# One decoder layer on eight cores: three small operations of the prior tiles change engines

## The chip, the cores and the metric

The kernel runs on the 8 cores of one Trainium2 chip. All cores run the same program on their own share of the tokens, and there is no communication between them. The metric is the device time of the slowest core, in microseconds (us). Each core has a matmul engine (TensorE, PE in the profile, with its weight loads as PEld), VectorE (DVE), ScalarE (ACT), GpSimd (POOL) and a queue that issues transfers (SyncE, SP).

## The reference, cut to what matters

One layer: RMSNorm, one combined projection, then two groups of heads side by side. Group A is a gated linear recurrence (GLA), group B a sliding-window attention. Then come the output projection, a SwiGLU and a per-layer gate. The part that the change touches is the recurrence over the prompt:

```python
hn  = rmsnorm(x, w_pre_mix)
z   = hn @ w_in                                   # k_g and the low-rank input of the gate among its columns
log_a = log_sigmoid(lr_g @ gla_gate_up + gla_gate_b) / 16
S_t = diag(a_t) S_{t-1} + k_t^T v_t               # token by token, o_t = q_t S_t
```

A core owns 256 prompt tokens. Instead of receiving the state from its neighbour it computes the state before its own tokens itself: it goes back over the 14 tiles of 128 tokens before them (zeros where there are none). For each prior tile it needs the keys, the decay from each token to the end of the tile and of all later prior tiles, and the sum of squares of each token, for its norm. log_sigmoid(g) is computed as min(g, 0) - ln(1 + exp(-|g|)).

## The kernel before, in words

Numbers are fp32, and a matmul in full precision is made of three: each operand is split into a large half (rounded to a shorter mantissa) and a small half (the rest). ScalarE writes the large half by a Copy, and another engine subtracts it from the original and gets the small half.

All engines walk the same hand-written list `ORDER`, and each executes the items that concern it, in the order of the list. Every engine's queue is in order, and waits on semaphores stand between instructions. So an item placed early in the list can hold everything behind it on its engine. SyncE issues its transfers in this order too.

The first part of the list is a loop over j = 0 to 16 that pipelines the prior tiles (tile i enters at j = i - 2 and leaves at j = i + 3), with the core's own projection units (24 or more matmuls on one 512 KB block of weights) and the windowed attention of its own tokens between. For a prior tile i:

- `p1load(i)` and `p1loadk(i)` (SP): transfer the tile once channel-major (`xt_raw`, three buffers) and once token-major (`xk_raw`, two buffers). `p1loadk(i)` waits for the squares of tile i-2, since they free its buffer; it stands in the queue of all transfers of the loop.
- `p1x(i)`: ScalarE splits `xt_raw` into `xth` (line 1093); GpSimd subtracts and gives `xtl` (line 979).
- `p1a(i)` (PE, line 1869): 24 matmuls of `xth`, `xtl` with the key and gate columns `klh`, `kll`.
- `p1sq(i)`: VectorE squares `xk_raw` and sums over the channels into `ss` (line 1443). `p1rs` (for two tiles): ScalarE Ln and Exp (1086, 1088), VectorE five tiny operations to `rs1` (1449 to 1457).
- `p1lr(i)`, `p1b(i)`: ScalarE copies the 16 gate columns, scaled by `rs1`, to `lr_s` (1098); PE transposes them (1875); ScalarE copies to `lr_t` (1103).
- `p1c(i)`: PE makes the gate logits in PSUM (1878); VectorE copies them to `la` (1466) and makes -|g| in `soft` (1468).
- `p1l(i)`: ScalarE Exp and Ln on `soft` (1106, 1108). `p1la(i)`: VectorE makes `la` (1471).
- `p1d(i)`: PE makes the sums of decays (1882, 1885); GpSimd keeps their running sum (929, 934); ScalarE takes the exponential from PSUM (1111); VectorE multiplies (rs2 at 1475, `kt` at 1478).

In iteration j the list holds, in this order: the loads of tile j+3, `p1x(j+2)`, `p1lr(j)`, `p1b(j-1)`, `p1c(j-2)`, `p1d(j-3)`, the units of this iteration with their splits (`wh` on ScalarE at 1004, `wl` on VectorE at 1372), `p1l(j-2)`, `p1sq(j+2)`, `p1la(j-2)`, a step of the windowed attention, `p1a(j+1)`, in odd iterations `p1rs`, and another attention step. Iteration 0 also squares and averages the core's own tokens. Iteration 1 takes the root of that mean (`root("X")`: ScalarE 1064, 1066, VectorE 1415 to 1420), normalises and splits the own tokens (`xn` 1425, `xh` 1078, `xl` 1434), and only then can the first unit run. In the attention steps VectorE adds the distances to the scores (`sc`, 1568), GpSimd normalises the probabilities (two operations at 921, one for each half of `sc`), PE transposes them (1994), and ScalarE copies the transposes out (1205). The second part of the list reads the prior tiles again (`xk`), and makes the state; its first transfer waits for the last `kt`.

## Time and profile before

| | before |
|---|---|
| median of 3 runs | 554.31 us (554.17 to 555.36) |
| profiled execution, its time | 553.93 us |
| profiled execution, span of the slowest core (core 5) | 552.1 us |
| spans of the eight cores | 547.6 to 552.1 us |
| busy: PE, DVE, ACT, POOL | 89%, 68%, 49%, 19% of the span |

The span goes from the first to the last instruction of a core; 1.8 us of the time lie around it. Busy shares are means over stages that have different limits: the loop over the prior tiles takes the first 178 us, the second pass over them some 80 us, and the feed-forward part and the rest is a nearly gapless stream of matmuls.

### The profile page before, as it was taken

How to read it: one execution, taken by the hardware profiler on the slowest of the kernel's cores; microseconds unless marked ns; L12 is line 12 of the kernel's file. 1: busy time of each engine (PE TensorE's matmuls, PEld its weight loads, DVE VectorE, ACT ScalarE, POOL GpSimd, SP SyncE). 2: the span in 40 equal slices, each digit the busy share in tenths (PEclk: the TensorE clock that was granted, in tenths of full speed). 3: DMA queues.
4: the chain of work that ended last, by engine and by line, in shares of the span. 5: the costliest groups of instructions: out<-in, count | busy, mean ns of one | idle time of the engine just before them, and what ended most of it. 6: DMA issues, size and time to landing. Idle time of an engine off the chain costs nothing.

```text
span 552.1 us, 9494 instructions; the slowest of 8 cores (547.6 to 552.1 us)
## 1 busy us (share of the span) xinstructions
PE 490.4 (89%) x3728; PEld 456.0 (83%) x3728; DVE 377.5 (68%) x635; ACT 272.2 (49%) x532; POOL 102.7 (19%) x102
## 2 busy tenths in 40 slices
PE   1879998969998697885899599999999999999797
PEld 1677887966896597885899399999999999999697
DVE  3578888887975849899693876666666654344684
ACT  4345465644555566341567464444444444444561
POOL 0311242445241404373010200000000000101200
PEclk9979999999999999997999979999999999999989
DMA  7998654433312443240366125555555555555331
GB/s 208 285 289 233 192 193 174 167 115 132 136 40 80 124 123 96 81 144 31 110 151 218 42 80 188 188 171 180 188 190 172 175 191 188 174 173 191 114 107 50
DMA packets 28732, 83.98 MB, mean 152 GB/s; under 512 B 4112, under 2 KB 7024, under 8 KB 28688
## 3 DMA queue, kind: packets, MB, share of 16 engines
q1 hardware_dynamic: 28688, 83.39, 46.8%
q8 instruction: 29, 0.48, 0.3%
q14 instruction: 15, 0.12, 0.1%
HBM read 82.02 MB, written 1.47 MB: 151 GB/s over the span
## 4 chain that ended last, share of the span: by engine, by line
PE 71%; DVE 16%; DMA 5%; ACT 4%; issue 3%; SPq 0%; DVEq 0%; ACTq 0%
PE ps L1821 51%; PE ps L1869 5%; PE ps L1901 3%; DMA xk<-in_x_tok 2%; DVE mix L1425 2%; DMA xt_raw<-in_x_ch 2%; DVE xkl L1484 2%; PE ps L1792 1%; DMA kl_raw<-in_w_kl 1%; PE ps L1878 1%; DVE tok_stat L1475 1%; PE ps L1838 1%; PE ps L1882 1%; DVE qd L1542 1%; PE ps L1923 1%
## 5 line engine op out<-in xcount | busy, mean ns | idle before, releaser
L1821 PE MATMUL ps<-xh,wh 128*128 128x264 f32 (+1 forms) x624 | 183.6, 294 | 8.5 <-DVE xl L1434 8.4
L1372 DVE TENSOR_TENSOR wl<-w_raw,wh 128x1024 fp32r<-128x1024 f32 x106 | 132.3, 1251 | 76.0 <-ACT wh L1004 75.6
L1821 PE MATMUL ps<-xl,wh 128*128 128x264 f32 (+1 forms) x624 | 180.2, 289 | 0.0
L1821 PE MATMUL ps<-xh,wl 128*128 128x264 f32 (+1 forms) x624 | 180.0, 288 | 0.0
L1004 ACT ACTIVATE wh<-w_raw 128x1024 fp32r<-128x1024 f32 x106 | 111.3, 1051 | 36.4 <-PE ps L1821 22.1
L1821 PEld LDWEIGHTS ps<-xh,wh 128*128 128x128 f32 x624 | 120.0, 192 | 11.0 <-issue 8.8
L1821 PEld LDWEIGHTS ps<-xl,wh 128*128 128x128 f32 x624 | 120.0, 192 | 0.3
L1821 PEld LDWEIGHTS ps<-xh,wl 128*128 128x128 f32 x624 | 119.5, 191 | 0.0
L979 POOL TENSOR_TENSOR xtl<-xt_raw,xth 128x1024 fp32r<-128x1024 f32 x13 | 32.3, 2483 | 97.6 <-ACT xth L1093 97.6
L1821 PE MATMUL ps<-gh,wh 128*128 128x264 f32 x176 | 50.1, 285 | 0.0
L1821 PE MATMUL ps<-gh,wl 128*128 128x264 f32 x176 | 50.0, 284 | 0.0
L1821 PE MATMUL ps<-gl,wh 128*128 128x264 f32 x176 | 49.9, 284 | 0.0
L1869 PE MATMUL ps<-klh,xth 128*128 128x272 f32 x112 | 35.8, 320 | 12.8 <-DVE xtl L1731 11.9
L1901 PE MATMUL ps<-kth,xkh 128*128 128x256 f32 x112 | 34.5, 308 | 8.6 <-DVE ktl L1488 6.4
L947 POOL TENSOR_TENSOR ssq<-ssq,sq 128x264 f32<-128x264 f32 x6 | 4.5, 758 | 192.5 <-ACT sq L1053 192.5
L1869 PEld LDWEIGHTS ps<-klh,xth 128*128 128x128 f32 x112 | 23.3, 208 | 15.6 <-issue 13.0
L1869 PE MATMUL ps<-klh,xtl 128*128 128x272 f32 x112 | 34.5, 308 | 0.0
L1869 PE MATMUL ps<-kll,xth 128*128 128x272 f32 x112 | 34.4, 307 | 0.0
L1484 DVE TENSOR_TENSOR xkl<-xk,xkh 128x512 fp32r<-128x512 f32 x28 | 24.0, 865 | 13.8 <-ACT xkh L1117 13.7
L1821 PEld LDWEIGHTS ps<-gh,wl 128*128 128x128 f32 x176 | 33.2, 188 | 0.0
L1821 PEld LDWEIGHTS ps<-gl,wh 128*128 128x128 f32 x176 | 33.1, 188 | 0.0
L1821 PEld LDWEIGHTS ps<-gh,wh 128*128 128x128 f32 x176 | 33.1, 188 | 0.0
(244 smaller groups left out, 865.9 us busy)
## 6 DMA issues: line engine op xcount, KB each, us to landing
w_raw<-in_w SPq DMA_DIRECT2D x106, 512.0 KB, 3.6
xk_raw<-in_x_tok SPq DMA_DIRECT2D x14, 512.0 KB, 6.1
xk<-in_x_tok SPq DMA_DIRECT2D x28, 256.0 KB, 2.8
xt_raw<-in_x_ch SPq DMA_DIRECT2D x13, 512.0 KB, 5.3
x<-in_x SPq DMA_DIRECT2D x2, 784.0 KB, 11.7
kl_raw<-in_w_kl SPq DMA_DIRECT2D x2, 544.0 KB, 7.9
out_y<-x SPq DMA_DIRECT2D x8, 132.0 KB, 1.8
xt_raw<-in_x_ch SPq DMA_DIRECT2D x2, 256.0 KB, 8.4
```

The lines of the kernel that those rows point to most:

```text
L979: TT(xtl[i % XT_RING][:], xt_raw[i % XT_RING], xth[s][:].bitcast(f32), ALU.subtract).then_inc(p_xtl, 1)
L1004: A_(wh[n % LARGE][:], w_raw[n % RING], ACT.Copy).then_inc(w_hi, 1)
L1372: V.tensor_tensor(wl[s][:], w_raw[s], wh[n % LARGE][:].bitcast(f32), ALU.subtract).then_inc(w_lo, 1)
L1425: V.scalar_tensor_tensor(norm_dst(name, k), norm_src(name, k), cols[:, col:col + 1], rs[:, 0:width(name)], ALU.mult, ALU.mult).then_inc(v_ ...
L1475: V.tensor_tensor(rs2[:, i:i + 2], rs1[:, i:i + 2], rs1[:, i:i + 2], ALU.mult).then_inc(v_rs2, 1)
L1484: V.tensor_tensor(xkl[j % XK_RING][:], xk2[j % XK_RING], xkh[s][:].bitcast(f32), ALU.subtract).then_inc(v_p2l, 1)
L1542: V.tensor_tensor(qd[i % 4][:, q, :, 0:w // 2].rearrange("p h (b s) -> p h b s", s=s), split_blocks(qm[:, q, :, 0:w], l)[:, :, :, 1, :], e ...
L1792: mm = MM(ps[:, g.bank, q * GK:q * GK + GK], o[a][:, k, q * P:q * P + P], w[b][:, at * 2 * P:at * 2 * P + 2 * P], start=(first and x_ == 0 ...
L1821: mm = MM(out, w[a][:, at * P:at * P + P], o[b], start=(first and x_ == 0), stop=(last and x_ == 2), skip_group_check=True)
L1838: MM(out, mean_w[:], xn[:, k, :] if name == "X" else sq_out(name, k)[:, 0:N], start=(k == 0 and name != "P"), stop=(k == KM - 1), skip_gro ...
L1869: mm = MM(ps[:, b, 0:KL], xx[a][:, k * P:k * P + P], ww[c][:, k, :], start=(k == 0 and x_ == 0), stop=(k == KM - 1 and x_ == 2))
L1901: mm = MM(out, xx[a][:, c * P:c * P + P], ww[b], start=(i == 0 and x_ == 0 and c % 2 == 0), stop=(i == PRE - 1 and x_ == 2), skip_group_ch ...
```

## The change

Three things move to other engines, in the items of the prior tiles:

- The small half `xtl` of tiles 1 to 13 is subtracted on VectorE and not on GpSimd, at the same place of the list (`p1x`).
- The squares of all 14 prior tiles are made on ScalarE (Square with an accumulated sum) and not on VectorE, at the same place of the list (`p1sq`). `p1loadk` and both halves of `p1rs` wait for ScalarE's semaphore.
- The logits are no longer copied from PSUM to `la`, and -|g| is no longer made on VectorE: ScalarE takes |g| straight from PSUM (Abs) at the head of `p1l`, the Exp gets the scale -1, and `p1la` reads the logits from PSUM. Item `p1c` has nothing left on VectorE.

```diff
--- before.py
+++ after.py
@@ -591,10 +591,10 @@
         xt_first, a_xt_first, v_xt_first = [sem(f"xt_first{h}") for h in range(2)], sem("a_xt_first"), sem("v_xt_first")
         gates_in = sem("gates_in")
         xk_in = [sem(f"xk_in{s}") for s in range(2)]
-        v_ssq, a_prs, v_prs, a_xth, p_xtl = sem("v_ssq"), sem("a_prs"), sem("v_prs"), sem("a_xth"), sem("p_xtl")
+        a_ssq, a_prs, v_prs, a_xth, v_xtl = sem("a_ssq"), sem("a_prs"), sem("v_prs"), sem("a_xth"), sem("v_xtl")
         t_kl, a_lr, t_lrt, a_lrt, t_lg = sem("t_kl"), sem("a_lr"), sem("t_lrt"), sem("a_lrt"), sem("t_lg")
-        v_rs2, v_lg = sem("v_rs2"), sem("v_lg")
-        v_soft, a_soft, v_la, p_la, t_dec, a_dec, v_kt = (sem("v_soft"), sem("a_soft"), sem("v_la"), sem("p_la"),
+        v_rs2 = sem("v_rs2")
+        a_soft, v_la, p_la, t_dec, a_dec, v_kt = (sem("a_soft"), sem("v_la"), sem("p_la"),
                                                          sem("t_dec"), sem("a_dec"), sem("v_kt"))
         xk2_in = [sem(f"xk2_in{s}") for s in range(XK_RING)]
         a_p2h, v_p2l, t_p2, a_pth, v_ptl = sem("a_p2h"), sem("v_p2l"), sem("t_p2"), sem("a_pth"), sem("v_ptl")
@@ -756,7 +756,7 @@
             def p1loadk(i):
                 s = i % 2
                 if i >= 2:
-                    sp.wait_ge(v_ssq, i - 1)
+                    sp.wait_ge(a_ssq, i - 1)
                 sp.dma_start(xk_raw[s][:], A["x_tok"][PRE - 1 - i, :, :]).then_inc(xk_in[s], 16)
 
             def p2load(j):
@@ -973,10 +973,6 @@
                        .broadcast_to([P, 4, N]), ALU.mult).then_inc(p_gg, 1)
                 elif what == "sq":
                     sum_squares(*a)
-                elif what == "p1x" and a[0]:
-                    i, s = a[0], a[0] % 2
-                    gp.wait_ge(a_xth, i)
-                    TT(xtl[i % XT_RING][:], xt_raw[i % XT_RING], xth[s][:].bitcast(f32), ALU.subtract).then_inc(p_xtl, 1)
                 elif what == "p1d":
                     p1d(*a)
                 elif what == "add" and a[1] % 2 == 0:
@@ -1082,10 +1078,14 @@
                 s = i % 2
                 if what == "p1rs":
                     c = slice(2 * i, 2 * i + 2)
-                    act.wait_ge(v_ssq, 2 * i + 2)
+                    act.wait_ge(a_ssq, 2 * i + 2)
                     A_(rt[:, c], ss[:, c], ACT.Ln, bias=cols[:, C_EPS:C_EPS + 1], scale=1 / D_MODEL).then_inc(a_prs, 1)
                     act.wait_ge(a_prs, 2 * i + 1)
                     A_(rt[:, c], rt[:, c], ACT.Exp, scale=-0.5).then_inc(a_prs, 1)
+                elif what == "p1sq":
+                    act.wait_ge(xk_in[s], 16 * (i // 2 + 1))
+
+                    A_(xk_raw[s][:], xk_raw[s][:], ACT.Square, accum_out=ss[:, i:i + 1]).then_inc(a_ssq, 1)
                 elif what == "p1x" and i:
 
                     act.wait_ge(xt_in[i % XT_RING], 16 * (i // XT_RING + (i % XT_RING > 0)))
@@ -1102,9 +1102,12 @@
                     wait(act, t_lg, i - 1)
                     A_(lr_t[s][:], ps[0:LR_PAD, p1_bank(i), KL:KL + P], ACT.Copy).then_inc(a_lrt, 1)
                 elif what == "p1l":
-                    act.wait_ge(v_soft, i + 1)
-                    A_(soft[s][:], soft[s][:], ACT.Exp).then_inc(a_soft, 1)
-                    act.wait_ge(a_soft, 2 * i + 1)
+                    act.wait_ge(t_lg, i + 1)
+                    wait(act, v_kt, i - 1)
+                    A_(soft[s][:], ps[:, p1_bank(i), GK:2 * GK], ACT.Abs).then_inc(a_soft, 1)
+                    act.wait_ge(a_soft, 3 * i + 1)
+                    A_(soft[s][:], soft[s][:], ACT.Exp, scale=-1.0).then_inc(a_soft, 1)
+                    act.wait_ge(a_soft, 3 * i + 2)
                     A_(soft[s][:], soft[s][:], ACT.Ln, bias=1.0).then_inc(a_soft, 1)
                 elif what == "p1d":
                     act.wait_ge(t_dec, i + 1)
@@ -1325,7 +1328,7 @@
                             act.wait_ge(xt_first[h], 16)
                             A_(xth[0][:, HALF * h:HALF * h + HALF], xt_raw[0][:, HALF * h:HALF * h + HALF], ACT.Copy
                                ).then_inc(a_xt_first, 1)
-                elif what in ("p1rs", "p1x", "p1lr", "p1b", "p1l", "p1d"):
+                elif what in ("p1sq", "p1rs", "p1x", "p1lr", "p1b", "p1l", "p1d"):
                     p1(what, *a)
                 elif what == "p2s":
                     p2split(*a)
@@ -1437,14 +1440,9 @@
 
             def p1(what, i):
                 s = i % 2
-                if what == "p1sq":
-                    dve.wait_ge(xk_in[s], 16 * (i // 2 + 1))
-
-                    V.scalar_tensor_tensor(xk_raw[s][:], xk_raw[s][:], 1.0, xk_raw[s][:], ALU.mult, ALU.mult,
-                                           accum_out=ss[:, i:i + 1]).then_inc(v_ssq, 1)
-                elif what == "p1rs":
+                if what == "p1rs":
                     c = slice(2 * i, 2 * i + 2)
-                    dve.wait_ge(v_ssq, 2 * i + 2)
+                    dve.wait_ge(a_ssq, 2 * i + 2)
                     dve.wait_ge(a_prs, 2 * i + 2)
                     V.tensor_scalar(um[:, c], ss[:, c], 1 / D_MODEL, EPS, ALU.mult, ALU.add).then_inc(v_prs, 1)
                     dve.wait_ge(v_prs, 5 * i + 1)
@@ -1455,20 +1453,17 @@
                     V.tensor_scalar(um[:, c], um[:, c], -3.0, -0.5, ALU.add, ALU.mult).then_inc(v_prs, 1)
                     dve.wait_ge(v_prs, 5 * i + 4)
                     V.tensor_tensor(rs1[:, c], um[:, c], rt[:, c], ALU.mult).then_inc(v_prs, 1)
-                elif what == "p1c":
-
-                    lg = ps[:, p1_bank(i), GK:2 * GK]
-                    dve.wait_ge(t_lg, i + 1)
-                    wait(dve, v_kt, i - 1)
+                elif what == "p1x" and i:
+                    dve.wait_ge(a_xth, i)
+                    V.tensor_tensor(xtl[i % XT_RING][:], xt_raw[i % XT_RING], xth[s][:].bitcast(f32), ALU.subtract
+                                    ).then_inc(v_xtl, 1)
+                elif what == "p1la":
+                    dve.wait_ge(a_soft, 3 * i + 3)
                     if i >= 2:
                         dve.wait_ge(t_dec, i - 1)
                         dve.wait_ge(p_la, i - 1)
-                    V.tensor_copy(la[s][:], lg).then_inc(v_lg, 1)
-                    dve.wait_ge(v_lg, i + 1)
-                    V.scalar_tensor_tensor(soft[s][:], la[s][:], -1.0, la[s][:], ALU.mult, ALU.min).then_inc(v_soft, 1)
-                elif what == "p1la":
-                    dve.wait_ge(a_soft, 2 * i + 2)
-                    V.scalar_tensor_tensor(la[s][:], la[s][:], 0.0, soft[s][:], ALU.min, ALU.subtract).then_inc(v_la, 1)
+                    V.scalar_tensor_tensor(la[s][:], ps[:, p1_bank(i), GK:2 * GK], 0.0, soft[s][:], ALU.min,
+                                           ALU.subtract).then_inc(v_la, 1)
                 elif what == "p1d":
 
                     if i % 2 == 0:
@@ -1730,7 +1725,7 @@
                             dve.wait_ge(a_xt_first, h + 1)
                             V.tensor_tensor(xtl[0][:, c], xt_raw[0][:, c], xth[0][:, c].bitcast(f32), ALU.subtract
                                             ).then_inc(v_xt_first, 1)
-                elif what in ("p1sq", "p1rs", "p1c", "p1la", "p1d"):
+                elif what in ("p1x", "p1rs", "p1la", "p1d"):
                     p1(what, *a)
                 elif what == "p2s":
                     p2split(*a)
@@ -1858,7 +1853,7 @@
             def p1(what, i):
                 s, b = i % 2, p1_bank(i)
                 if what == "p1a":
-                    wait(pe, p_xtl, i)
+                    wait(pe, v_xtl, i)
                     wait(pe, v_kt, i - 3)
                     xx, ww = (xth[s], xtl[i % XT_RING]), (klh, kll)
                     for k in range(KM):
```

## Rows read from the trace of the kernel before

**Rows 1.** Windows, core 5: PE, PEld, DVE, ACT, POOL busy (x); PEclk, DMA share, GB/s.

```profile
0.00:178.00 178.00, 150.29 (x967) 128.57 (x968) 130.78 (x232) 87.72 (x202) 52.73 (x34) 0.98 0.55 174
```

**Rows 2.** Timeline of PE, 41 to 178 us; brackets: idle before, releaser.

```profile
61.75 0.48 PE L1882 MATMUL ps<-la,later 128*128 128x256 f32 x1 [0.96 <-DVE la L1471]
...
88.30 0.49 PE L1936 MATMUL ps<-zsk,z 64*128 64x256 f32 x2 [1.60 <-DVE sc L1568]
...
113.94 0.48 PE L1882 MATMUL ps<-la,later 128*128 128x256 f32 x1 [2.30 <-DVE la L1471]
...
121.00 0.52 PE L1994 MATMUL ps<-ident,sc 128*128 128x128 f32 x3 [2.13 <-ACT sc L1205]
...
129.64 0.36 PE L1869 MATMUL ps<-klh,xth 128*128 128x272 f32 x1 [0.90 <-DVE kt L1478]
...
140.12 0.49 PE L1936 MATMUL ps<-zsk,z 64*128 64x256 f32 x2 [1.09 <-DVE sc L1568]
...
176.07 0.48 PE L1882 MATMUL ps<-la,later 128*128 128x256 f32 x1 [1.69 <-DVE la L1471]
```

**Rows 3.** Chain that ended last, in order of time: start, us, what.

```profile
22.74 8.97 DMA xt_raw<-in_x_ch
...
33.86 1.78 DVE lnb L1415
...
38.63 0.48 DVE xl L1434
```

**Rows 4.** Timeline of SyncE: issues of transfers.

```profile
11.44 0.56 SPq L754 DMA_DIRECT2D xt_raw<-in_x_ch  x1
21.42 0.33 SPq L760 DMA_DIRECT2D xk_raw<-in_x_tok  x1
...
22.74 0.63 SPq L754 DMA_DIRECT2D xt_raw<-in_x_ch  x1
```

**Rows 5.** Timeline of ACT.

```profile
23.60 1.06 ACT L1093 ACTIVATE xth<-xt_raw 128x1024 fp32r<-128x1024 f32 x1 [3.86 <-DMA xt_raw<-in_x_ch]
...
117.49 0.27 ACT L1098 ACTIVATE lr_s<-ps,tok_stat 128x16 f32<-128x16 f32 x1 [4.12 <-issue]
...
119.79 0.58 ACT L1205 ACTIVATE sc<-ps 128x512 f32<-128x512 f32 x1
```

**Rows 6.** Windows of core 5 at the start, columns as in rows 1.

```profile
22.00:23.00 1.00, 1.00 (x10) 1.00 (x9) 0.87 (x2) 0.00 (x0) 0.00 (x0) 1.00 0.81 152
28.00:30.00 2.00, 1.69 (x14) 1.70 (x15) 1.11 (x3) 1.31 (x2) 0.00 (x0) 1.00 1.05 328
34.00:36.00 2.00, 1.96 (x5) 1.19 (x6) 1.96 (x2) 0.14 (x1) 1.21 (x1) 0.57 0.98 307
```

**Rows 7.** Groups by line and form, 0 to 260 us: busy, mean ns, idle.

```profile
L979 POOL TENSOR_TENSOR xtl<-xt_raw,xth 128x1024 fp32r<-128x1024 f32 x13 | 32.3, 2483 | 97.6 <-ACT xth L1093 97.6
...
L1443 DVE SCALAR_TENSOR_TENSOR xk_raw<-xk_raw 128x1024 f32<-128x1024 f32 x14 | 19.9, 1423 | 0.4 <-DMA xk_raw<-in_x_tok 0.2
...
L1111 ACT ACTIVATE soft<-ps 128x256 f32<-128x256 f32 x14 | 5.4, 383 | 9.0 <-PE ps L1885 9.0
...
L1197 ACT ACTIVATION_READ_ACCUMULATOR sc<-sc,st 128x1 f32 x16 | 3.0, 187 | 0.0
```

**Rows 8.** One tile's instructions (tok_stat): ns min/median/max, first and last start.

```profile
L1478 DVE SCALAR_TENSOR_TENSOR kt<-ps,tok_stat,soft x14: 472/484/487, 64.8 to 177.7; 128x256 f32<-128x256 f32 x14
...
L1475 DVE TENSOR_TENSOR tok_stat<-tok_stat x7: 152/2316/2362, 62.4 to 174.2; 128x2 f32<-128x2 f32 x7
```

**Rows 9.** Timeline of DVE.

```profile
29.91 1.23 DVE L1372 TENSOR_TENSOR wl<-w_raw,wh 128x1024 fp32r<-128x1024 f32 x1 [0.89 <-ACT wh L1004]
...
111.79 2.10 DVE L1471 SCALAR_TENSOR_TENSOR la<-la,soft 128x256 f32<-128x256 f32 x1
```

**Rows 10.** Timeline of POOL: the two normalising operations together.

```profile
108.01 5.60 POOL L921 TENSOR_TENSOR sc<-sc,st 128x1024 f32<-128x1024 f32 x2 [0.34 <-DVE st L1591]
```

**Rows 11.** Timeline of ACT on core 3, span 547.6 us.

```profile
28.91 1.06 ACT L1093 ACTIVATE xth<-xt_raw 128x1024 fp32r<-128x1024 f32 x1 [0.28 <-DMA xt_raw<-in_x_ch]
```

## The prediction

> **What bounds the kernel now.** I read the profile from the outside in: the windows of busy time by stage, the idle times of PE in the stage that the change touches, the chain of waits at the start, and the queues (SyncE, ScalarE, VectorE, GpSimd) around each idle place. All edits lie in the loop over the prior tiles, the first 178 us [rows 1]. There PE has 150.3 us of work and 27.7 us without any. From 41 us on it stands still only seven times, for 0.96, 1.60, 2.30, 2.13, 0.90, 1.09 and 1.69 us, together 10.67 us [rows 2]. So freeing VectorE, busy for 131 us of the 178, or GpSimd, 53 us, is worth at most these 10.67 us, and only where VectorE is what PE waits for. Before 41 us PE isn't what counts: the chain goes from a transfer of `xt_raw`, issued at 22.74 and 8.97 us under way, through ScalarE (the split of that tile, then the root that stands behind it in its queue) to VectorE's `lnb` at 33.86, and then the normalising and splitting of the own tokens, on which the first unit waits [rows 3]. What is lost or won there shifts everything behind it, one for one. The second pass starts at the last `kt`, which follows the seventh stall, so the loop's end carries through too.
>
> **Why VectorE is late.** VectorE instructions with two operands in SBUF wait while GpSimd runs one of its own. The operation at 1475 has 2 elements per partition, takes 0.15 us when free, and has a median of 2.32 us [rows 8]: it sits out the 2.48 us subtraction of `xtl` on GpSimd [rows 7]. `lnb` (1415) takes 1.78 us in the chain where a similar two-operand step, `xl`, takes 0.48 [rows 3]. `la` at 111.79 takes 2.10 [rows 9], behind the normalising that holds GpSimd from 108.01 to 113.61 [rows 10]. But the operation at 1478, with one operand in PSUM and one in SBUF, never took more than 0.487 us in 14 times [rows 8].
>
> **Part 1, the subtraction moved to VectorE.** On GpSimd 13 times 2.48 us, 32.3 us [rows 7]; on VectorE 13 times about 1.23, the duration of the same subtraction of the same size for weights [rows 9], 16 us. The gain is the released stalls, taken place by place.
> - Start: `xth` of tile 3 ends 1.06 us after the landing [rows 5]. VectorE's new `xtl` then takes 1.2, and ends when ScalarE's root is ready too; `lnb` follows at 0.45 to 0.5 in place of 1.78. Gain 1.2.
> - 129.64: PE waited for a `kt` behind a blocked 1475. Now it stands behind `xtl` (1.2 us instead of about 2.5), and the stall of 0.90 goes. At worst nothing is gained.
> - 140.12: scores behind blocked squares and a blocked `la`. Both are gone: 1.09 gained, at worst 0.5.
> VectorE must now wait, in its queue, for ScalarE's `xth`, which waits for PE's previous `p1a`; behind it stand `kt`, `wl` and `la`. They are not due for another 3 us of `p1a` or unit at each place that I followed, so I cost this at nothing; without that cover it is up to 1 us per tile.
>
> **Part 2, squares moved to ScalarE.** 14 times 1.42 us leave VectorE (19.9 us); ScalarE gets 14 times 1.06 (its Copy of the same size [rows 5]) plus 0.19 for the read of the sum [rows 7], less the overlap of neighbours of 0.1: 16 us. With Abs, 5.4 us more, ScalarE rises from 88 to 110 us of 178 [rows 1]. The Trainium skill (ScalarE: Activation LUTs, Rules for kernel authors) says that multiplications and the like belong on VectorE, not on ScalarE. The rows in fp32 have the two equal, about 1.25 against 1.2 to 1.3 us unblocked; by the rule the part would be a loss of its own at every tile, by the rows only a shift of load.
>
> What the squares do cost is order. At the start, SyncE stood from 12.0 to 21.42 us at the third `xk_raw`, which waits for the squares of tile 0 [rows 4]. VectorE had done these by then. ScalarE comes to them only behind the split of tile 2, for which it waits until 23.60 [rows 5]; its squares end at 23.60 + 0.96 + 1.06 + 0.13 = 25.75. So this transfer, and in the queue behind it two weight blocks and the `xt_raw` of tile 3, issued at 22.74 [rows 4], go 4.35 us later. Is that hidden by transfers still on the way? Hardly: at 22 to 23 us the rate had already fallen to 152 GB/s, against 328 later [rows 6]. I take 0.5 us of relief: the landing moves by 3.8, bounds 1.2 (the 152 GB/s stretch and an early core, below) and 4.35. With the 1.2 gained on `lnb` the first unit's end moves by +2.6 (0 to +3.2).
>
> **Part 3, Abs on ScalarE.** VectorE loses the copy and -|g|, some 0.85 us a tile. The chain unit, evict, Exp, Ln, `la`, next `p1d` on PE becomes longer by Abs, 0.44 (0.383 for an activation of this size from PSUM [rows 7], and the handover), and `la` from PSUM costs 0.06 more (0.484 at 1478 [rows 8] against 0.42): 0.5. It counts where that chain ends a stall: at 61.75, at 176.07, and at 88.30, where the squares, their Ln and Exp and Abs stand in one row on ScalarE ahead of the scores. Together +1.5 (1.0 to 2.0). Elsewhere `p1a`, 3 us, covers it.
>
> **The place at 113.94 and 121.00.** The normalising stays on GpSimd. `la` now needs no second SBUF operand and has no squares ahead of it: ready at about 109.8, while PE asks at 111.64, and the 2.30 go. What stays blocked is `p1rs` on VectorE, which ends at about 114.0, just after GpSimd's 113.61; before, it was blocked again by `xtl` and ScalarE's `lr_s` came at 117.49 [rows 5]. From there to the copy of the transposes at 119.79 were 2.30 us; Abs and squares make it 3.9. So that copy starts at 117.9, and PE's second transposing at 119.1 instead of 121.00. Net gain 1.9 over both stalls (0 to 3.5): the first wait goes and the second, formerly 2.13, becomes 2.3.
>
> **Sum.** +2.6 + 1.5 - 1.9 - 0.9 - 1.1 = +0.2 us on the span of 552.1, so 552.3. The profiled execution's time was 553.93, the median of the runs is 554.31, 0.4 more; I predict **554.5 us**. A run of this kernel can tell about 0.2%, 1.1 us, from no change.
>
> **Rivals.**
> - **A, the start hides the hold (chance 0.29).** The queue of transfers still has enough to move, so `xt_raw` of tile 3 lands at most 1.2 us later, and that is paid back by `lnb`. For it: the previous `xt_raw`, issued at 11.44, landed only at 23.60 [rows 4, 5], and core 3 had the tile at 28.91, earlier by 2.8 us, with the same list [rows 11]. Against it: the fall of the rate. Sum 1.5 - 3.9 = -2.4: 551.9 us, faster. Below a shift of about 2.5 us it decides.
> - **B, ScalarE's queue becomes the bound in the loop (0.18).** Its 22 us more come in blocks of 1.7 us ahead of `xth`, `lr_s` and the copy of the transposes. If `lr_s` at the 117.49 place comes no earlier than 115.9, the copy is as late as before and the 1.9 are gone; the sum is +2.1: 556.4 us, slower. For it: ScalarE's own late places are already second in two stalls. Against it: 68 us of its loop are free.
> - **C, the clock (0.09).** PE's pause ahead of `p1a` of tile 3 grows from 2.4 to about 5.5 us. After the shorter pause the granted clock stood at 0.57 in 34 to 36 us [rows 6]. It cost nothing, as PE waited for `xl` meanwhile. If the low level lasts past the first unit, 3 us more of work at half speed cost 1.5: 556.0 us.
> - **D, the forecast (0.44).** Loss at the start and gain in the loop cancel, to 1.1 us either way with 0.41 and a gain of a little more with 0.03.
>
> **How the numbers follow.** Same: 0.41 of D. Faster: A and the edge of D, 0.32. Slower: B and C, 0.27. The range for 8 in 10 reaches from A's 551.9 less 0.5 for a larger gain at 113.94, 551.4, to B's 556.4 and 0.4 for a landing at its bound, 556.8. D's own range is 553.2 to 555.6.
>
> **What would show it.** In the changed kernel: third `xk_raw` issued at 25.5 to 26 on most cores (21.42 before), ScalarE's split of tile 3 at 34.5 to 36; `lnb` at 0.5 us; no VectorE instruction of the loop over 1.5 us except around the two normalisings; no PE stall on `kt` or `sc` near 127 and 137 in old time; stalls on `la` near 62 and 176 longer by 0.5. GpSimd about 32 us less busy. Wrong I would be by the start above all: a landing that hardly moves makes it faster, and a ScalarE that keeps `xth` or `lr_s` from PE, stalls of PE for `lr_s` or `xtl` in mid loop, makes it slower.

## The result, and the profile after

The changed kernel took 560.31 us (median of 10 runs, 558.82 to 573.67), the kernel before, run beside it on the same chip, 555.36. The ratio is **1.0089, 95% interval 1.0069 to 1.011**: 4.9 us slower. Some executions of any of these kernels take some per cent longer while the cores of one half of the chip are granted a lower clock; ratios here leave them out, and where few others are left the interval is wide. I had predicted 554.5, with 0.27 for slower and a range that ends at 556.8. The profiled execution took 558.72 us against 553.93; its slowest core is core 1 with 556.9 us, and before it was core 5 with 552.1. Which core is slowest changes: in ten executions of the changed kernel it was core 1, 3, 1, 4, 3, 3, 6, 4, 5 and 5, in the mean 4.1 us above the mean of the eight.

The engines did what the diff says. Busy time of the slowest core, first part of the page:

```profile
PE 493.3 (89%) x3728; PEld 458.7 (82%) x3728; DVE 344.5 (62%) x592; ACT 292.6 (53%) x574; POOL 68.7 (12%) x89
```

GpSimd is 34 us less busy than before, VectorE 33 less, ScalarE 20 more. The new and moved operations cost about what was forecast; only `la` from PSUM takes 0.42 us and not 0.48. Groups by line and form, core 5, 0 to 260 us, columns as in [rows 7]:

```profile
L1458 DVE TENSOR_TENSOR xtl<-xt_raw,xth 128x1024 fp32r<-128x1024 f32 x13 | 15.9, 1223 | 25.8 <-ACT xth L1093 25.8
L1088 ACT ACTIVATE xk_raw<-xk_raw 128x1024 f32<-128x1024 f32 x14 | 14.6, 1045 | 2.2 <-DMA xk_raw<-in_x_tok 2.2
...
L1465 DVE SCALAR_TENSOR_TENSOR la<-ps,soft 128x256 f32<-128x256 f32 x14 | 5.9, 420 | 8.2 <-ACT soft L1111 8.2
...
L1107 ACT ACTIVATE soft<-ps 128x256 f32<-128x256 f32 x14 | 5.2, 371 | 0.0
L1088 ACT ACTIVATION_READ_ACCUMULATOR xk_raw<-xk_raw 128x1 f32 x14 | 2.6, 185 | 0.0
```

Nearly all of VectorE's waits for GpSimd are gone too. One tile's instructions (tok_stat), core 5, ns min/median/max; this line answers to L1475 of [rows 8], whose median was 2316:

```profile
L1470 DVE TENSOR_TENSOR tok_stat<-tok_stat x7: 151/154/1177, 69.8 to 173.3; 128x2 f32<-128x2 f32 x7
```

And of the seven stalls of [rows 2] four are left: those at 113.94, 129.64 and 140.12 are no more. Timeline of PE, core 5, 41 to 182 us, brackets as there:

```profile
67.19 0.48 PE L1877 MATMUL ps<-la,later 128*128 128x256 f32 x1 [1.38 <-DVE la L1465]
...
94.27 0.49 PE L1931 MATMUL ps<-zsk,z 64*128 64x256 f32 x2 [2.13 <-DVE sc L1563]
...
124.65 0.41 PE L1989 MATMUL ps<-ident,sc 128*128 128x128 f32 x2 [2.16 <-ACT sc L1208]
...
178.22 0.58 PE L1877 MATMUL ps<-la,later 128*128 128x256 f32 x1 [2.10 <-DVE la L1465]
```

Together 7.77 us instead of 10.67. So VectorE's part went as argued, and still every instruction above stands later than its counterpart before. Why is in the chain of the slowest core (start, us, what, from 11 us on), which answers to [rows 3]:

```profile
11.19 12.62 DMA xt_raw<-in_x_ch
...
23.83 1.06 ACT xth L1093
24.88 1.05 ACT xk_raw L1088 x2
...
25.95 0.33 SPq L760
...
27.27 10.79 DMA xt_raw<-in_x_ch
...
38.08 1.06 ACT xth L1093
39.13 0.48 ACT lnb L1060
...
40.39 0.39 PE ps L1870
40.78 1.15 PE ps L1873 x2
41.93 5.74 PE ps L1864 x24
47.67 4.44 PE ps L1816 x24
52.11 3.67 PE ps L1839 x16
```

The chain now goes through ScalarE's split of tile 2 and its squares before SyncE may issue the third `xk_raw`. The `xt_raw` of tile 3 behind it is issued at 27.27 us and is 10.79 us under way; on the slowest core before these were 22.74 and 8.97 [rows 3]. In the mean of the eight cores the issue moved from 22.70 to 26.82, the time under way from 8.56 to 8.91. Windows of core 1, columns as in [rows 1], show what the queue's hold leaves:

```profile
22.00:23.00 1.00, 1.00 (x10) 1.00 (x9) 0.00 (x0) 0.00 (x0) 0.00 (x0) 1.00 0.28 113
24.00:28.00 4.00, 2.73 (x9) 1.27 (x7) 1.55 (x3) 3.46 (x7) 0.00 (x0) 1.00 0.00 0
...
36.00:46.00 10.00, 5.61 (x21) 4.74 (x22) 6.73 (x12) 4.58 (x10) 0.00 (x0) 0.50 0.94 285
```

Nothing moves for four microseconds, in which core 5 of the kernel before moved 278 GB/s (its window of 24 to 28 us). Core 5 of the changed kernel moves nothing either; the six others, which issue up to a microsecond sooner, 27 to 143 GB/s, and all eight before 253 to 392. And after PE's pause of 8.07 us, 36 to 46 us run at a granted clock of 0.50, the lower level (1.2 of 2.4 GHz).

I compare the kernels below by marks: the start of the same matmul in PE's order, read from the timeline of every core, as mean of the eight cores (and core 5 alone, the core of my prediction); the last mark is the end of the last matmul. The "low-rank mark" is the start of the low-rank matmuls of the first units. The "loop" is from the stall at 61.75 to the one at 176.07.

| step, from the mark before to | forecast | mean of 8 | core 5 |
|---|---|---|---|
| low-rank matmuls of the first units, 45.60 to 49.21 | +2.6 | +3.6 | +5.0 |
| `la`, 61.75 | +0.5 | +0.4 | +0.4 |
| scores, 88.30 | +0.5 | +0.9 | +0.5 |
| transposes, 121.00 | -1.9 | -1.4 | -2.3 |
| `p1a`, 129.64 | -0.9 | 0.0 | -1.0 |
| scores, 140.12 | -1.1 | -1.1 | -1.0 |
| `la`, 176.07 | +0.5 | +0.5 | +0.5 |
| sum | +0.2 | +3.0 | +2.1 |

So the start costs 3.6 us in the mean, the first `la` 0.4, and the loop gives back 1.0 (115.2 before, 114.2 after); at the last matmul the mean is still 3.0 us later. The latest of the eight cores moves further: at the low-rank mark from 47.25 (core 2) to 52.04 us (core 1), +4.8, and at the last matmul from 548.53 (core 5) to 553.28 (core 1), +4.75. Core 5 alone ends 1.2 us earlier than before, though its loop ends 2.1 later; a single core says little, as its span runs from 550.9 to 558.4 us over the ten executions.

### The profile page after: what moved, and what is told of

Its sections match the earlier page's. It is cut to its first block, busy times and chain, and to the rows that moved or that the text cites. A ratio compares the mean times of both kernels' runs of the same rounds, so it can differ in the third digit from the quotient of the medians.

```text
span 556.9 us, 9480 instructions; the slowest of 8 cores (550.9 to 556.9 us)
## 1 busy us (share of the span) xinstructions
PE 493.3 (89%) x3728; PEld 458.7 (82%) x3728; DVE 344.5 (62%) x592; ACT 292.6 (53%) x574; POOL 68.7 (12%) x89
## 4 chain that ended last, share of the span: by engine, by line
PE 72%; DVE 12%; ACT 7%; DMA 4%; issue 3%; SPq 2%; ACTq 0%; DVEq 0%
PE ps L1816 52%; PE ps L1864 6%; DMA xt_raw<-in_x_ch 4%; PE ps L1896 4%; DVE mix L1428 2%; DVE xkl L1479 2%; PE ps L1877 2%; PE ps L1787 1%; PE ps L1873 1%; DVE qd L1537 1%; PE ps L1918 1%; PE ps L1880 1%; DVE kd L1532 1%; ACT xk_raw L1088 1%; ACT wh L1000 1%
## 5 line engine op out<-in xcount | busy, mean ns | idle before, releaser
L1458 DVE TENSOR_TENSOR xtl<-xt_raw,xth 128x1024 fp32r<-128x1024 f32 x13 | 15.9, 1223 | 28.3 <-ACT xth L1093 28.3
L1816 PEld LDWEIGHTS ps<-gh,wl 128*128 128x128 f32 x176 | 33.2, 188 | 0.0
L1896 PE MATMUL ps<-ktl,xkh 128*128 128x256 f32 x112 | 32.2, 287 | 0.0
L1896 PE MATMUL ps<-kth,xkl 128*128 128x256 f32 x112 | 32.0, 286 | 0.0
```

The lines of the kernel that those rows point to most:

```text
L1458: V.tensor_tensor(xtl[i % XT_RING][:], xt_raw[i % XT_RING], xth[s][:].bitcast(f32), ALU.subtract).then_inc(v_xtl, 1)
L1816: mm = MM(out, w[a][:, at * P:at * P + P], o[b], start=(first and x_ == 0), stop=(last and x_ == 2), skip_group_check=True)
L1896: mm = MM(out, xx[a][:, c * P:c * P + P], ww[b], start=(i == 0 and x_ == 0 and c % 2 == 0), stop=(i == PRE - 1 and x_ == 2), skip_group_ch ...
```

## The experiments

Kernels of one batch ran on one chip and share the runs of the kernel before. In the last batch, on another chip, before itself took 561.9 us or more; its two ratios are against these times.

**The hold alone, and the hold taken away.** First the order of iteration 0 repaired in the changed kernel:

```diff
-            add("p1x", 2)
             add("p1sq", 0)
             add("p1sq", 1)
+            add("p1x", 2)
```

> The changed kernel with one thing different: in iteration 0 the squares of tiles 0 and 1 stand in the list ahead of the split of tile 2, so ScalarE does them as soon as their tiles land. Theory H (the loss is the hold of SyncE's queue at the start): the third xk_raw goes out at about 21.5 us again on every core (25.0 to 26.0 in the changed kernel), ScalarE's split of tile 3 starts at 29 to 33 us, the low-rank matmuls at 42 to 46, 1 us ahead of the kernel before, and the time is 0 to 3 us below the kernel before, ratio 0.995 to 1.000. Rival R (ScalarE has too much work in the loop): the start is repaired but the time stays 2 us or more above before, ratio 1.004 or more.

Measured: 1.0006 (0.9989 to 1.0022). The third `xk_raw` is issued at 21.0 to 22.6 us, the low-rank mark is back at 45.13. Then the hold alone, put into the kernel before:

```diff
                 if i >= 2:
                     sp.wait_ge(v_ssq, i - 1)
+                if i == 2:
+                    sp.wait_ge(a_prs, 2)
```

> The kernel before with one wait added: SyncE issues the third xk_raw only when ScalarE has finished the Exp of tiles 0 and 1 (about 25.1 us instead of 21.4). No work moves. Theory H: xt_raw of tile 3 lands 3 to 5 us later, later on one core of a pair than on the other, the low-rank matmuls start 3 to 5 us later, and the time is 3 to 5 us above before, ratio 1.005 to 1.009. Rival R: the hold is hidden by transfers under way, below 1 us, ratio at most 1.002.

Measured: 1.0068 (1.0045 to 1.0091), third `xk_raw` at 24.8 to 26.8, low-rank mark at 50.10 in the mean and 53.18 at the latest. The hold alone costs nearly what the whole change costs. Both are shown: it does the harm, and without it the change as a whole gains nothing.

**The squares.** The changed kernel with its squares back on VectorE (parts 1 and 3), and the kernel before with only its squares on ScalarE (part 2). The edit swaps these two, with the semaphore's name and the engines' lists of steps:

```diff
-                    V.scalar_tensor_tensor(xk_raw[s][:], xk_raw[s][:], 1.0, xk_raw[s][:], ALU.mult, ALU.mult,
-                                           accum_out=ss[:, i:i + 1]).then_inc(v_ssq, 1)
+                    A_(xk_raw[s][:], xk_raw[s][:], ACT.Square, accum_out=ss[:, i:i + 1]).then_inc(a_ssq, 1)
```

> The changed kernel with all squares back on VectorE; the subtraction on VectorE and Abs on ScalarE stay. Theory H: VectorE gets to the squares of tile 0 only behind its own subtraction of tile 2, which waits for ScalarE's split of tile 2 (list order), so the hold is the same or longer: third xk_raw at 26 us, time 3 to 6 us above before, ratio 1.005 to 1.010. Rival R: ScalarE is relieved by 16 us, so the loss is gone or halved, ratio at most 1.003.

> The kernel before with only the squares on ScalarE. Theory H: the same hold as in the changed kernel, third xk_raw at 25 to 26 us, lnb still blocked by GpSimd (1.8 us), time 4 to 6 us above before, ratio 1.007 to 1.011. Rival R: a loss in proportion to ScalarE's load, 2 to 3 us, spread over the loop and not at the start.

Measured: parts 1 and 3 0.9998 (0.998 to 1.0017), part 2 1.0118 (1.009 to 1.0146). The first surprised me: its hold is longer (`xk_raw` at 26.7 to 28.4 us, since the squares now stand behind `xtl` of tile 2 on VectorE), its low-rank mark 50.99 is later than with the whole change (49.21), and it still ends with the kernel before. Its loop takes 109.4 us; before 115.2, after 114.2, part 2 alone 115.8. So in the changed kernel the squares on ScalarE cost 4.8 us inside the loop as well; put alone into the kernel before they cost 0.6 there.

**Without the hold, part by part.** Each with the order of iteration 0 as above: parts 1 and 3; part 2; part 1; and part 3, which has no hold.

> Parts 1 and 3 of the change (subtraction on VectorE, Abs on ScalarE), squares of prior tokens on VectorE as before, and in iteration 0 the squares of tiles 0 and 1 put ahead of tile 2's subtraction, so that SyncE's queue is not held. Theory S (the hold at the start costs 3 to 5 us whatever else, and the squares on ScalarE cost some 4 us inside the loop): third xk_raw issued by 22.6, tile 3 landed by 33.6, loop from 61 to 176 in about 110 us instead of 115, a run 4 to 6 us shorter than the kernel before, ratio 0.989 to 0.993. Rival C (a PE that pauses longer at the start gives a faster loop through its clock, so the loop gain of the earlier run with squares on VectorE was paid for by its late start): low-rank matmuls start near 45 us, the loop takes 113 to 115 us, ratio 0.998 to 1.002.

> Part 2 alone (squares of prior tokens on ScalarE, the rest as before), with the squares of tiles 0 and 1 ahead of ScalarE's split of tile 2. The same part with the hold ran at 1.0118. Theory S: the start is repaired (third xk_raw by 22.6, tile 3 landed by 33.6), 4 to 5 us come back, and what is left is the squares' load on ScalarE in the loop: 115 to 117 us from 61 to 176, ratio 1.001 to 1.005. Rival (ScalarE's load costs nothing where its queue has room): ratio 0.997 to 1.000. Rival (the earlier loss was mostly ScalarE's load, not the hold): ratio above 1.007.

> Part 1 alone (subtraction on VectorE), with the squares of tiles 0 and 1 ahead of tile 2's subtraction on VectorE; absolute values and squares on VectorE as before. Theory S (two moves fill VectorE without relieving it, but it has room): POOL 34 us less busy, VectorE 16 us more, loop 112 to 115 us, ratio 0.994 to 1.000. Rival (the loop's gain of parts 1 and 3 together comes from the subtraction's place, that is from GpSimd's 5.6 us instructions that held VectorE's port): most of the gain is here, ratio 0.990 to 0.993. Rival (VectorE becomes late around the normalisings): ratio above 1.002.

> Part 3 alone (absolute values of the gate logits on ScalarE, clamp read from PSUM by VectorE), everything else as before. Theory S (0.5 us more on three waits for la, GpSimd's hold of the port at 113.94 met by one VectorE instruction less): loop 114 to 116 us, ratio 0.998 to 1.002. Rival (the loop's gain of parts 1 and 3 together sits here, because the copy of the logits and the minimum leave VectorE where it meets GpSimd's port): loop 110 to 112 us, ratio 0.990 to 0.994.

Measured: no interval for parts 1 and 3; part 2 0.9954 (0.9792 to 1.0117), part 1 0.9871 (0.9667 to 1.0074), part 3 0.9937 (0.9845 to 1.0029); none of the intervals excludes 1, so they decide between none of the ranges stated. The marks at 176.07 and at the end, mean of the cores: before 176.51 and 546.88; parts 1 and 3 171.23 and 542.67; part 2 178.21 and 549.38; part 1 172.52 and 544.47 (541.8 over its six cores with a mean granted clock of 0.968 to 0.981; the other two had 0.925 and 0.918); part 3 177.92 and 548.78. The rival that a longer pause of PE at the start makes the loop faster is refuted: with the low-rank mark at 45.15, parts 1 and 3 take 109.9 us for the loop, with the mark at 50.99 109.4. Two of these were then timed again, and parts 1 and 2 together (no Abs) for the first time:

> The kernel with parts 1 and 3 and the squares of tiles 0 and 1 on VectorE ahead of tile 2's subtraction, timed again, as its first comparison left too few undisturbed pairs for an interval. Theory S (its profile of that time, cores' ends 4.2 us earlier in the mean and 3.7 us on the slowest): ratio 0.991 to 0.994. Rival (the profile was a lucky one): ratio 0.997 to 1.000.

> Part 1 alone (subtraction on VectorE, squares of tiles 0 and 1 ahead of tile 2's subtraction), timed again. Theory S (nearly the whole gain of the loop is part 1's, and Abs costs 0.4 us at each of three stalls but frees VectorE of as much elsewhere): ratio 0.989 to 0.993, as with parts 1 and 3. Rival (Abs is worth something by itself, as VectorE is late with its copy and minimum): ratio 0.994 to 0.998. Rival (Abs is a loss): ratio below 0.989.

> Parts 1 and 2 (subtraction on VectorE, squares on ScalarE) without Abs, with the squares of tiles 0 and 1 ahead of tile 2's split. The whole change in that order ran at 1.0006. Theory S (ScalarE's row ahead of the transposes' copy becomes 0.35 to 0.45 us shorter): loop 112.5 to 113.5 instead of 113.7 us, ratio 0.997 to 1.000. Rival (Abs matters more where ScalarE is loaded, as it stands in one row with the squares): ratio 0.992 to 0.996. Rival (the copy and the minimum back on VectorE are late there): ratio above 1.002.

Measured: parts 1 and 3 **0.9905 (0.9873 to 0.9938)**; part 1 0.9893 (0.9859 to 0.9928); parts 1 and 2 0.9934 (0.9901 to 0.9968), its mark at 176.07 at 172.90. Part 1 carries the gain, 3.9 us in the loop in both of its traces; I had given it 0.994 to 1.000 at first, and the rival there, that most of the gain is here, was right. Beside it the ratios can't tell part 3 from nothing (the intervals of parts 1 and 3 and of part 1 overlap). Part 2 costs: with all three parts and no hold the ratio is 1.0006, without part 2 it is 0.9905. With the squares on ScalarE, leaving out Abs gave 0.9934, below my 0.997 to 1.000 and inside the rival's range: Abs would cost more where it stands in one row with the squares. The traces don't show it as longer stalls (from the low-rank mark to the end of the loop PE stands still for 8.3 us without Abs and for 7.9 with it), only in the loop's mean (112.9 against 113.7), and the two ratios come from two chips: it stays open.

**Where the squares cost.** In the loop they stand ahead of the attention's copy in ScalarE's queue. Timeline of ACT, core 5, of the changed kernel with the order of iteration 0 repaired:

```profile
119.27 0.42 ACT L1111 ACTIVATE soft<-soft 128x256 f32<-128x256 f32 x1
119.60 1.04 ACT L1088 ACTIVATE xk_raw<-xk_raw 128x1024 f32<-128x1024 f32 x1
120.55 0.19 ACT L1088 ACTIVATION_READ_ACCUMULATOR xk_raw<-xk_raw 128x1 f32 x1
120.64 0.58 ACT L1208 ACTIVATE sc<-ps 128x512 f32<-128x512 f32 x1
```

and of parts 1 and 3, second timing, at the same place:

```profile
114.75 0.42 ACT L1107 ACTIVATE soft<-soft 128x256 f32<-128x256 f32 x1
115.07 1.07 ACT L1204 ACTIVATE sc<-ps 128x512 f32<-128x512 f32 x2
```

From the start of Ln to that of the copy are 1.37 us in the one and 0.32 in the other. PE's stall for this copy is 2.15 and 1.42 us; the one for the scores near 88 is 2.13 and 1.36. To separate order from load, I moved only the squares' place:

```diff
-        if j + 2 < PRE:
-            add("p1sq", j + 2)
         if 0 <= j - 2 < PRE:
             add("p1la", j - 2)
         beside(3 * j + 1)
+        if j + 2 < PRE:
+            add("p1sq", j + 2)
```

> The whole change with the squares of tiles 0 and 1 ahead of tile 2's split (as in the run that brought the start back), and, from the second iteration on, each iteration's squares put behind the attention steps of the same iteration in ScalarE's queue instead of ahead of them. Theory S (1.1 us of squares stand ahead of ScalarE's copies of the scores and transposes, and PE waits for these): the stalls near 88 and 119 fall from 2.14 and 2.15 to about 1.4 each as with squares on VectorE, loop from 61 to 176 in 111 to 112.5 instead of 113.7 us, ratio 0.995 to 0.999. Rival (it is the load of ScalarE, not the order): the stalls stay or another appears, loop 113.5 to 115 us, ratio 1.000 to 1.003.

Measured: **0.9952 (0.9922 to 0.9982)**, with all three parts in and the order of iteration 0 repaired. Timelines of core 5 there, ACT and then PE:

```profile
116.01 0.42 ACT L1111 ACTIVATE soft<-soft 128x256 f32<-128x256 f32 x1
116.33 1.06 ACT L1208 ACTIVATE sc<-ps 128x512 f32<-128x512 f32 x2
117.29 1.06 ACT L1088 ACTIVATE xk_raw<-xk_raw 128x1024 f32<-128x1024 f32 x1
```

```profile
117.54 0.41 PE L1989 MATMUL ps<-ident,sc 128*128 128x128 f32 x2 [1.12 <-ACT sc L1208]
```

The stall near 119 fell from 2.15 to 1.12 us; the one near 88 stayed at 2.13, against my expectation. The loop takes 112.0 us instead of 113.7. By the ratios (1.0006, 0.9952, and 0.9905 with the squares on VectorE) about half of the squares' price was their place in the queue, by the loop's time (113.7, 112.0, 109.4 us) two fifths.

The larger part of that price is TensorE's clock. Some cores had the upper level through the whole loop, others fell to the lower. Windows over the loop with the order repaired, core 6 and core 3, and with parts 1 and 3, core 5, columns as in [rows 1]:

```profile
59.20:170.20 111.00, 104.55 (x724) 90.14 (x724) 65.87 (x125) 74.46 (x182) 18.43 (x17) 1.00 0.40 139
```

```profile
60.80:176.40 115.60, 109.16 (x724) 93.63 (x724) 65.96 (x125) 74.43 (x182) 18.43 (x17) 0.96 0.39 133
```

```profile
60.50:169.80 109.30, 104.38 (x724) 90.08 (x724) 77.08 (x143) 64.12 (x162) 19.41 (x17) 1.00 0.40 140
```

The same 724 matmuls with the same stalls take 111.0 us on core 6 and 115.6 on core 3, which is at the lower level for 10.3 us of them. The table has the loops that way (us; PE without work is the sum of its idle times from the low-rank mark to the end of the loop, the same on every core to 0.1 except where named):

| kernel | PE without work | loop at the upper level throughout | mean of 8 |
|---|---|---|---|
| before | 10.7 (8.5 and 9.1 on cores 6, 7) | 114.3 (cores 4, 5) | 115.2 |
| changed | 7.9 | 111.0 (core 5) | 114.2 |
| changed, order repaired | 7.9 | 111.0 (core 6) | 113.7 |
| the same, squares later | 6.8 | 110.0 (cores 0, 7) | 112.0 |
| parts 1 and 3, second timing | 6.4 | 109.4 (all) | 109.4 |
| part 1, second timing | 6.5 to 7.1 | 110.5 (cores 1, 3) | 111.3 |

Of the 4.4 us between 113.7 and 109.4, 1.7 are the longer stalls and what goes with them (111.0 less 109.4) and 2.7 the falls of the clock, which the second timing of parts 1 and 3 doesn't have. Placing the squares later took 1.0 off the first and 0.7 off the second. What is left lies at the stall near 88 (2.13 us, and 1.36 with the squares on VectorE), where six of the eight cores still fall.

**The queue repaired instead of the order.** The changed kernel with its order of work untouched; only SyncE issues the third `xk_raw` later, behind the `xt_raw` of tile 3:

```diff
                     p1load(2)
-                    p1loadk(2)
 ...
                 elif what == "p1loadk":
+                    if a[0] == 3:
+                        p1loadk(2)
                     p1loadk(*a)
```

> The whole change as made, its order of work untouched; only SyncE's queue differs: the third xk_raw, which waits for the squares of tile 0, is put behind the two weight blocks and the xt_raw of tile 3. Theory S (the loss at the start is the hold of what stands behind that transfer in the queue): xt_raw of tile 3 is issued at 17 to 22 us and lands by 31, the ratio falls from 1.009 to 1.001 or below; where the transfers of 24 to 28 us are then moved into the empty time, the start is up to 3 us earlier than in the kernel before, ratio down to 0.995. Rival (ScalarE's later squares and own queue delay the start by themselves): ratio 1.004 to 1.009 though the tile lands early.

Measured: 1.0007 (0.9986 to 1.0029). Timeline of SyncE, core 5, this kernel:

```profile
12.07 2.12 SPq L749 DMA_DIRECT2D w_raw<-in_w  x2
16.55 0.33 SPq L754 DMA_DIRECT2D xt_raw<-in_x_ch  x1
26.52 1.37 SPq L760 DMA_DIRECT2D xk_raw<-in_x_tok  x2
```

The same wait is still there, at 26.52, but `xt_raw` of tile 3 no longer stands behind it: the tile is split at 31.5 to 33.0 us instead of 33.2 to 38.1. Two repairs of different kind, the order of squares and the order of transfers, give the same 1.0006 and 1.0007. ScalarE's late squares cost nothing against the kernel before, but they cost what I had hoped to win: tile 3 has landed at 27.5 to 28.4 us, 3.3 us earlier than before in the mean, and its split waits for ScalarE, which holds the squares of the late third `xk_raw` ahead of it. Both gains together, in parts 1 and 3:

> Parts 1 and 3, squares on VectorE with those of tiles 0 and 1 ahead of tile 2's subtraction, and SyncE's third xk_raw behind the xt_raw of tile 3. Theory S (both gains add): start 0 to 3 us earlier than with the order alone, loop in 110 us, ratio 0.985 to 0.992. Rival (the start isn't set by the tile's landing once that is early, but by the normalising of the own tokens): start as with the order alone, ratio 0.991 to 0.993.

Measured: 0.9878 (0.9831 to 0.9925), not told apart from 0.9905. Tile 3 is now split at 28.4 to 29.7 us, in the mean 2.4 us earlier than in the kernel before, and the low-rank mark stays at 44.97 (44.57 without). Chain of core 2, in order of time:

```profile
21.68 8.60 DMA xk_raw<-in_x_tok
...
30.30 1.23 DVE xk_raw L1443 x2
31.54 1.14 DVE wl L1372
32.68 1.14 DVE xtl L1460
33.81 0.49 DVE lnb L1415
```

The rival stated there was right: the late `xk_raw` and its squares, ahead of `xtl` and `lnb` in VectorE's queue, are the next thing that ends last. The landing of tile 3 decides, by these two kernels, only while it is later than about 31 us (an estimate: `lnb` starts 2.2 us behind the split where the landing decides, and at 33.2 to 34.6 us here).

## Why the prediction was wrong

**The step that failed is the start, "+2.6".** Its mechanism was right: the third `xk_raw` was to go at 25.5 to 26 us and went at 24.99 to 26.03; `lnb` was to fall from 1.78 to 0.45 to 0.5 and fell to 0.56. Wrong was the size, +3.6 in the mean of the cores and +4.8 on the latest, in three ways.
- The landing. I moved it by 3.8 us, at most 4.35: the shift of the issue, less 0.5 us of relief. Split times of tile 3 were 28.9 to 32.9 us before and 33.2 to 38.1 after: 4.5 later in the mean, 5.2 at the latest. In the mean 4.1 of this is the issue and 0.35 the time under way (8.56 and 8.91 us; 8.85 with the hold alone). So there was no relief: the transfer took no less time behind the pause.
- The core. I had worked with core 5 of one execution, while the time is that of the slowest. In each pair of cores 0 and 1, 2 and 3, and so on the one that issued `xt_raw` of tile 3 later, by 0.3 to 1.0 us, had it later by 1.6 to 4.6 us. The same shows with the hold alone (33.6 against 37.5 on cores of one pair), and without any hold: before, core 2 issued 1.2 us behind core 3 and had the tile 4.0 later. In the profiled execution of before three pairs happened to issue within 0.25 us and split within 0.9. The latest core thus took 1.4 us more under way than the latest before (10.8 against 9.4).
- The clock, my rival C, had a share. On core 1 24 matmuls of `p1a` took 5.74 us and are on the chain; the split of tile 3 to the low-rank mark took 13.96 us there, with the lower level until 47.9 us, and 13.21 on core 5, where it ended at 45.4. In the kernel before that stretch took 14.3 on every core. So the gain on `lnb` is 1.1 us at best, 0.9 in the mean, 0.4 on core 1, where the clock gave about 0.75 of it back. I had let that begin only past the first unit.

**"-1.9", "-0.9" and "-1.1" in the loop** are the second step that failed: with Abs's terms I had -2.9 from 61.75 to 176.07, and the mean of the cores got -1.0. On core 5 they came as -2.3, -1.0 and -1.0, each within half a microsecond. That is the one core whose clock stayed up there. The seven others fell to the lower level between 123.7 and 129.8 us, behind the 2.13 to 2.16 us that PE stands still for the transposes. Windows of the same matmuls, core 1 and then core 5, as [rows 1]:

```profile
130.00:134.00 4.00, 4.00 (x22) 4.00 (x22) 0.00 (x0) 1.01 (x2) 0.00 (x0) 0.60 0.00 0
```

```profile
125.80:129.80 4.00, 4.00 (x29) 3.42 (x28) 0.00 (x0) 2.00 (x3) 0.00 (x0) 1.00 0.00 0
```

From the transposes to `p1a` core 5 needs 7.68 us, core 1 9.19; from `la` to the scores 27.1 and 28.7; from the scores to the transposes 30.4 and 32.0. Three falls of the clock, at 68, 99 and 130 us, cost core 1 1.6, 1.6 and 1.5 us against core 5, 4.7 together, and eat up what the released stalls gave, 3.3 us at the upper level (114.3 to 111.0). In the mean of the cores the -0.9 became 0.0 by it. With the order repaired again seven of eight fell there, with the queue repaired all eight. In the three traces of parts 1 and 3 with the queue as it was, where the stall for the transposes is 1.42 us, no core falls behind it and all eight take 7.68; with the squares placed later (1.12 us) all eight take 7.68 too. The stall's length alone isn't the rule, though: in the kernel before it was 2.13 us, and the clock fell behind it on only two cores, 0 and 2. What else decides I can't say. I had costed rival C at the start only; PE's stalls have the clock as a second price wherever they are.

**"+1.5" for Abs** was right in size for the three places together: +0.4, +0.5 to 0.9, +0.5. At 88.30 it is not Abs alone: the stall there is 1.36 us with Abs on ScalarE and the squares on VectorE, and 2.13 with both on ScalarE. At 88.30 and before the transposes I had put squares and Abs in one row on ScalarE, foreseen 3.9 us there, and booked the second stall as 2.3 (it is 2.16), without asking what it would be with the squares elsewhere (1.42). So rival B holds in a milder form: ScalarE did not become the bound, `xth` and `lr_s` came in time, but the squares there cost 1.0006 less 0.9905, 1 per cent, by longer stalls and by the clock behind them. I had it at 556.4 us through the place before the transposes alone.

**"Rows in fp32 have the two equal".** By the row that holds: 1.045 + 0.185 us on ScalarE, and on VectorE 1.22 + 0.08 when nothing blocks it. The Trainium skill (ScalarE: Activation LUTs, Rules for kernel authors) puts multiplications on VectorE; the runs agree in the outcome, for a reason that isn't the instruction's price but the place in the queue and the clock. On part 1 the SBUF — State Buffer page of the Trainium skill (SBUF: two separate sides) has the pair of ports that VectorE and GpSimd share as an exclusive lock; the trace agrees: without GpSimd's 2.48 us subtraction the median of the small two-operand step is 154 ns, not 2316, and it exceeds that (1177 ns, and 1811 at another step) only around the normalisings that stayed there. I valued the loop's places at 3.9 us (-1.9 - 0.9 - 1.1), the first of them in part through Abs, and part 1 alone takes 3.9 off the loop. That the two agree is partly luck: alone it leaves 1.70 us of the stall at 113.94 and takes nearly all of the one for the transposes, while the whole change does the reverse, as forecast.

Of the rivals: A (the start hides the hold) is refuted by every run with the hold. B and C each held a part. D's sum was 0.2. In the mean of the cores it came to +3.0: 1.0 us more at the start than forecast, and 1.9 us less from the loop (-1.0 for -2.9), there by the clock and not by the stalls. The slowest core had +4.8; the other 1.8 us are that the latest core lay 1.6 us above the mean before and 3.4 after.

**Open.** Why cores of a pair split by up to 4.6 us after a short difference in issue isn't shown by any run here. Nor is how much of those 1.8 us is the change and how much the choice of the two profiled executions: in other executions the kernel before had its slowest core 3.0 and 3.4 us above the mean (the first and the third batch), the changed kernel 4.1. Also open is why the kernel with the order repaired is 1.5 us ahead at the mark of 176.07 (175.00 against 176.51) and level at the end; it has 17.6 us of low clock between 178 and 266 us where before has 12.5.

## What to carry to other kernels

When an operation changes its engine, first list who waits for its semaphore: here the dear part was not 1.2 us of squares but a load queue that waited for them, now behind a wait of another engine. Where a queue of transfers would run dry, give the shift of the issue in full, allow for the spread between cores, and take the slowest; the cheap repair is to move the held transfer behind those that need no waiting. Where a stall of PE ends with work of another engine, what stands ahead of that work has two prices, the stall and the clock behind it. And test moves one by one: the change as a whole was 0.9% slower, one part of it with the order kept 1% faster.

## What the runs showed of the hardware

- Holding the queue of transfers cost the whole shift of the issue, and the pause won nothing back: 4.1 us later in issue, 4.5 in landing, with 8.9 us under way for 8.6 (means of eight cores). Cores of a pair that issued the same load 0.3 to 1.0 us apart had it 1.6 to 4.6 us apart; without the hold, in the kernel before, 1.2 us became 4.0.
- Of eight cores, the one without a fall of its clock in the loop had the forecast's numbers within 0.5 us. In this kernel a stall of 2.1 us was followed by the lower level on seven of eight cores, in the kernel before one as long on two; one of 1.1 or 1.4 at the same place on none. In the changed kernel's loop, cores at the lower level for 0, 4, 7 and 10 us took 111.0, 112.6, 114.2 and 115.7 us. In four microseconds of `p1a` 22 matmuls started at a granted clock of 0.60, 29 at 1.00.
